# Value products of the ended pair ahead of the next turning, in both attentions of a two-layer diffusion block

## The diff under test

In each step in which a pair has just ended, its value products are issued ahead of the turning of the step, not behind it. This holds for every such step of both layers. The order on VectorE and ScalarE, all buffers and all waits inside the functions are as before.

```diff
                     if turned_beside(layer, n) is not None:
                         turned_mod(turned_beside(layer, n))
-                    turn(n)
                     if n and last_step(layer, n - 1) is not None:
                         values(last_step(layer, n - 1), n - 1)
+                    turn(n)
                 values(len(pairs) - 1, len(steps) - 1)
```

## The program it belongs to

```python
SEQ, CTX_LEN, HEAD_DIM, A_HEADS, A_KV_HEADS, B_HEADS, DEPTH = 256, 256, 64, 8, 2, 4, 2

def gqa_core(q, k, v):
    s = jnp.einsum('bqkgd,bnkd->bkgqn', q, k).astype(jnp.float32) * (HEAD_DIM ** -0.5)
    p = jax.nn.softmax(s, axis=-1).astype(v.dtype)
    return jnp.einsum('bkgqn,bnkd->bqkgd', p, v)

def neighbourhood_attention(q_x, k_x, v_x, q_c, k_c, v_c, rel_bias):
    ...
        p = jax.nn.softmax(jnp.concatenate([s_win, s_ctx], axis=-1), axis=-1).astype(v_x.dtype)
        p_win = p[..., :n_win].reshape(B, B_HEADS, GRID_W, wr, NA_WIN_COLS)
        p_ctx = p[..., n_win:]
        o = jnp.einsum('bhjrc,brjchd->bjhd', p_win, v_win) + jnp.einsum('bhjl,blhd->bjhd', p_ctx, v_c)
    ...

def reference(...):
    for layer in range(DEPTH):
        ...  # modulated norm, input projection
        mx, mc = token_mixers(...)      # attention A, attention B, pooling; gates; output projection
        x = x + g1 * mx
        ...  # modulated norm; layer 0: dense SwiGLU, layer 1: 8 experts, top 2
        x = x + g2 * fx
    return rms_norm(x, final_g)
```

## The kernel as it stood

| | us |
|---|---|
| median of 3 runs (1946.33 to 1947.47) | 1946.44 |
| the profiled execution's own time | 1946.46 |
| its span in the trace | 1944.6 |
| TensorE matmul busy | 1900.7 (98%) |
| VectorE busy | 603.1 (31%) |
| ScalarE busy | 449.6 (23%) |
| 117 to 165 us (in layer 0's attention), 48.00 us: matmul busy, granted clock | 45.94, 1.00 |
| 845 to 890 us (layer 1's attention), 45.00 us: matmul, VectorE, ScalarE busy | 40.37, 32.06, 34.62 |
| the same, granted clock | 0.92 |

### One profiled run, no edit

The page is one execution under the profiler, slowest core; times in us unless marked ns, Lnnn a source line. Parts: engine busy times, 40 slices in busy tenths (PEclk is TensorE's granted clock), DMA queues, the critical chain, the costliest instruction groups (busy, mean ns, idle before and its releaser), DMA issues.

```text
span 1944.6 us, 48442 instructions
## 1 busy us (share of the span) xinstructions
PE 1900.7 (98%) x22336; PEld 1386.6 (71%) x22337; DVE 603.1 (31%) x1194; ACT 449.6 (23%) x759; POOL 409.3 (21%) x126
## 2 busy tenths in 40 slices
PE   6999999999999999999999999999999999999997
PEld 4875888898888888968986666666666666666664
DVE  4355332253632545475541011110211111120112
ACT  4357322243222224465440000100000000000001
POOL 2400444435546454304530000000000000000000
PEclk8999999999999999999999999999999999999999
DMA  8352332226353655303589999999999999999990
GB/s 343 133 197 85 111 101 95 89 86 238 132 193 133 238 224 185 130 23 131 174 311 384 403 408 382 377 381 408 398 375 397 387 408 380 380 393 401 409 375 25
DMA packets 70144, 506.60 MB, mean 261 GB/s; under 512 B 7793, under 2 KB 8049, under 8 KB 9265
## 3 DMA queue, kind: packets, MB, share of 16 engines
q1 hardware_dynamic: 69552, 501.08, 66.3%
q0 software_dynamic: 384, 2.36, 0.3%
HBM read 502.36 MB, written 1.05 MB: 259 GB/s over the span
## 4 chain that ended last, share of the span: by engine, by line
PE 82%; issue 9%; POOL 5%; DMA 1%; DVE 1%; ACT 1%; SPq 0%; DVEq 0%; POOLq 0%; ACTq 0%
PE bank L1525 30%; PE bank L1537 14%; PE bank L937 10%; PE bank L939 10%; PE bank L938 10%; POOL w_lo L583 5%; DMA start_slab<-in_w_mod 1%; PE pv_bank L1288 1%; PE turned_pair L1270 1%; PE bank L972 1%; PE bank L1246 0%; PE bank L1539 0%; PE bank L1251 0%; PE turned_pair L1511 0%; PE bank L1511 0%
## 5 line engine op out<-in xcount | busy, mean ns | idle before, releaser
L1525 PE MATMUL bank<-moe_slab,HE 128*32 128x256 f32 x10752 | 592.8, 379 | 1.3 <-DVE GT L2847 1.3
L1525 PEld LDWEIGHTS bank<-moe_slab,HE 128*32 128x32 f32 x10752 | 348.7, 110 | 231.2 <-DVE GT L2847 1.8
L583 POOL TENSOR_TENSOR w_lo<-slab,w_hi 128x2048 fp32r<-128x2048 f32 (+3 forms) x88 | 369.0, 4196 | 540.3 <-ACT w_hi L1742 540.3
L937 PE MATMUL bank<-H_HI,w_hi 128*128 128x512 f32 (+1 forms) x912 | 321.6, 353 | 0.4 <-POOL H_LO L851 0.3
L938 PE MATMUL bank<-H_LO,w_hi 128*128 128x512 f32 (+1 forms) x912 | 319.6, 350 | 0.0
L939 PE MATMUL bank<-H_HI,w_lo 128*128 128x512 f32 (+1 forms) x912 | 319.5, 350 | 0.0
L1537 PE MATMUL bank<-moe_slab,GE 128*32 128x256 f32 x4032 | 299.8, 379 | 0.0
L1539 PE MATMUL bank<-moe_slab,GE 128*32 128x256 f32 x1344 | 299.1, 379 | 0.0
L1537 PEld LDWEIGHTS bank<-moe_slab,GE 128*32 128x32 f32 x4032 | 166.6, 110 | 115.0
L2844 DVE TENSOR_TENSOR GT<-SE,bank 128x256 f32<-128x256 f32 x56 | 23.6, 421 | 631.8 <-ACT SE L2082 631.8
L2080 ACT ACTIVATE SE<-bank 128x256 f32<-128x256 f32 x56 | 21.4, 383 | 772.0 <-PE bank L1525 772.0
(11 more groups left out here) (289 smaller groups left out, 2022.9 us busy)
## 6 DMA issues: line engine op xcount, KB each, us to landing
moe_slab<-in_moe_up SPq DMA_DIRECT2D x224, 1024.0 KB, 7.3
moe_slab<-in_moe_w SPq DMA_DIRECT2D x112, 1024.0 KB, 7.2
slab<-in_w_in SPq DMA_DIRECT2D x38, 1024.0 KB, 4.9
slab<-in_ffn_w SPq DMA_DIRECT2D x30, 1024.0 KB, 4.9
row_slab<-in_w_mod_rows SPq DMA_DIRECT2D x28, 1024.0 KB, 7.1
start_slab<-in_w_mod SPq DMA_DIRECT2D x8, 1024.0 KB, 17.1
slab<-in_w_proj SPq DMA_DIRECT2D x8, 1024.0 KB, 4.8
slab<-in_w_out SPq DMA_DIRECT2D x8, 1024.0 KB, 4.9
```

Source lines behind the costliest of these rows:

```text
L583: engine.tensor_tensor(lo, raw, hi.bitcast(F32), ALU.subtract).then_inc(done, 1)
L937: mm(out, lhs[0], rhs[0], start=start, stop=False)
L1525: ins = mm(outs[t // 2][32 * b:32 * b + 32, 256 * (t % 2):256 * (t % 2) + 256], rows[t], w[:, 256 * b:256 * b + 256], start=first and t != ...
```

## Expected

The prediction took TensorE as nearly always busy in both attentions, waiting here and there for VectorE's scaled probabilities. Its terms, -2.5 - 0.5 + 1.6 = -1.4 us, gave 1945.0 us, range 1942.3 to 1948.3.

## Timing with the edit

| | before | after |
|---|---|---|
| median, us (6 runs each) | 1946.26 | 1954.09 |
| lowest to highest, us | 1944.04 to 1947.47 | 1952.38 to 1955.32 |
| profiled execution, us, and its span | 1946.46, 1944.6 | 1955.32, 1953.5 |
| layer 0's attention, us | 71.77 | 80.66 |
| layer 1's attention, us | 46.30 | 43.86 |

A forecast was written before the change was run, and what follows sets the result against it.

The forecast's parts named there:

- The step that failed: Layer 0's attention: filling its 1.16 us wait for scaled probabilities was counted as a gain of 0.5 us.
- the end: End of layer 1's attention: value products put into the 2.08 us wait let the last turning come some 2.5 us earlier.
- the cost: Layer 1's GQA pairs: 0.4 us more each for about four pairs, 1.6 us in all.
- The loop of a GQA pair: Layer 1: products, half a turning, copies and exponentials close a loop of 6.47 us, about 6.6 with hand-overs, against 6.21.
- A term that was put too low: Layer 1's neighbourhood pairs, paced by VectorE, would take back little of the 1.6 us cost.
- The other side that was named: Layer 1's GQA pairs: short idles lower TensorE's clock, kernel near 1951 us; slower by over 0.2% given 0.12.

## Afterwards

### Why the prediction was wrong

**The cause.** The change made the kernel 0.4% slower (1954.09 against 1946.26 us) because in the first layer's attention TensorE, moved ahead in its own order, met a ScalarE whose order had stayed as it was. A pair's value products (its turned, that is transposed, probabilities times the values) go into the one PSUM bank `pv_bank`, and ScalarE copies the result out of it only behind the copies of the next turning and another step's exponentials. Once that turning runs behind the value products of a latent pair, the result copy comes 3 us after those products have ended (products to 132.4 us, copy from 135.5), and the products of the context pair that follows, now at the head of their step, stand and wait for it: three times, 1.4 to 1.6 us each (ahead of the two other moved context pairs TensorE has products of the modulation to do). The layer's last products, which were not moved, waited 1.11 us (0.57 before), so that the waits for the result copy came to 5.6 us. With the result copy moved one step earlier and all else as in the change, these waits were gone, the first layer's attention fell from 80.66 to 73.17 us (71.77 before the change), and the kernel from 1954.09 to 1945.97 us. That gives back 7.5 of the 8.9 us lost there, most of it the 5.6 us of waits and 1.6 us that a slow clock had cost at the end of the layer.

**The rest of the 8.9 us.** The moved products also wait for the turned copies in the first layer, 1.03, 1.03 and 2.35 us, since ScalarE starts on them later (it is itself idle for 1.85 us until the turning behind the waiting context products). All of TensorE's waits in that attention came to 11.0 us against 3.9 before. At the end of that layer there are no scores left to fill the gap: TensorE was busy for 1.02 of 3.20 us, and the 16 products behind that idle time took 3.54 us instead of 1.95:

```profile
core 0: us, PE busy (x), PEclk, DMA share, GB/s
189.00:192.20 3.20, 1.02 (x8) 1.00 0.03 5
192.20:196.00 3.80, 3.63 (x17) 0.55 0.00 0
```

This is the view by stretches of the kernel after, with the granted clock as PEclk: 0.55 in the second stretch, so nearly all of it at the 1.2 GHz level. The Trainium skill, "TensorE: Matmul & The Clock Gate", part 1 on the clock gate, says that a hardware monitor halves TensorE's clock from 2.4 to 1.2 GHz when it has been idle of late; on the two levels the trace agrees, with 1.95 us for such products at a granted clock of 1.00 (130 to 142 us) and 3.54 us here.

**The step that failed: the first layer was counted as a gain of 0.5 us.** I took it as bounded by one wait that can be filled (1.16 us; the layer has three, 2.6 us in all) and asked only whether the turned copies would be ready in time. I did not follow the other condition of the moved products, that `pv_bank` be empty, through ScalarE's order, nor the pairs of two kinds that alternate there. The first layer cost 8.9 us. With only the latent pairs' products moved there it cost 1.4 us: the next turning, ahead of the context products, covers most of the wait for the result copy. With only the context pairs' products moved it cost 3.2 us: but for the layer's last pair no wait for the result copy came up, but later turnings waited longer for scaled probabilities (3.9 us in all against 2.6), and a slow clock behind the longest of these waits cost 1.7 us. So about half of the loss needs both kinds moved.

**The second layer: the end held, the cost was too high.** With the second layer alone changed, the kernel took 1943.97 us against 1946.69 (ratio 0.999, 0.9981 to 0.9999), and its attention 43.70 us against 46.30. The forecast for that layer was a gain of 2.5 us at the end less a cost of 1.6 in four GQA pairs, 0.9 in all; with the whole change it gained 2.4. Counted from the second turning of one pair to that of the next, the last pair gained 2.3 us, near the 2.5: its products ran in the wait and at a granted clock of 1.00, 1.95 us instead of 3.63 at 0.57 (879 to 883 us before). The loop of a GQA pair through TensorE and ScalarE, forecast at 6.47 us by its durations and 6.6 with hand-overs, came out at 6.47 and 6.48, against 6.20 and 6.21 before. Only two pairs slowed to it, not four, so it cost 0.5 us and not 1.6; with the result copy one step earlier they took 6.20 and 6.21 us again.

**A term that was put too low.** The neighbourhood pairs, "paced by VectorE", were to take back little of that cost; the first of them went from 7.14 to 6.51 us, a gain of 0.6 us beside the one at the end. Before, the chain ran from VectorE's scaled probabilities through the turning and the products behind it to the next scores, for which VectorE waited (0.40 and 0.39 us), and the turnings waited for VectorE in turn (1.03 and 2.08 us). With the products ahead, the scores follow the turning at once, and from 878.5 us on VectorE had no more waits for scores. This reading rests on the traces; it was not tried by itself.

**The other side that was named.** I looked for a slower kernel in the second layer, by a lower clock in its GQA pairs (near 1951 us). That did not happen: the granted clock of 859 to 896 us after the change was 1.00. The one drop of the clock that the change added in the attentions, 1.6 us, was in the first layer.

**What stays open.** Of the 7.8 us between the medians, the two attentions make 6.5 in the profiled executions. The profiled execution of the change lost another 2.4 us where nothing was moved, 1.1 ahead of the first attention and 1.3 behind the second, and it was 1.2 us above the median of its runs. Ahead, the first score started at 117.2 to 117.3 us in three of the six kernels profiled and at 118.1 to 118.3 us in the three whose first-layer latent products were moved, among them the one with the result copy earlier, which was as fast as the kernel before; whether that is more than chance, one execution of each cannot tell. Behind, this execution took 1059.5 us from the second layer's pooling to its end, the five others 1058.0 to 1058.4. Whether any of the 2.4 us belongs to the change was not tried.

### What to carry to other kernels

Before an operation is moved ahead in one engine's order, list all that it waits for, and walk each wait through the in-order queue of the engine that answers it: here the waits that were filled came to 2.6 us in the first layer, and the copy that frees the buffer the moved products needed began 3 us after its contents were ready. When one engine's order changes, see whether the order of the engine that drains its buffers has to change with it; here the result copy put one step earlier gave 7.5 us back. Where two kinds of steps alternate, cost them together: alone they cost 1.4 and 3.2 us, together 8.9.

### What was not expected of the hardware

Nothing new beside the clock: idle spells of about 2 us (2.35 us in the first layer after the change, 2.08 us in the second layer before it) were each followed by 16 products at 3.5 to 3.6 us instead of 1.95, at a granted clock of 0.55 and 0.57. A wait of 2.08 us with the result copy moved earlier was not: the products behind it took 1.95 us, at 1.00. And at the start of the second layer, before and after the change, a wait of only 0.58 us behind 16 small matmuls (outputs of 128x8) was followed by 5 us at a granted clock of 0.66. So the length of a single wait did not tell whether the clock would fall.
